# One expert's first weight rows freed in halves, its token gather interleaved row by row, and one convolution to each step of the vector engine

**Profile.** How to read it: one execution, slowest core, us unless ns; L and a number is a source line. 1 busy time by engine, 2 the same in 40 slices (tenths; PEclk the granted TensorE clock), 3 DMA queues, 4 the chain that set the end, 5 groups by cost and what they waited for, 6 DMA issues and landing times.

```text
span 1166.7 us, 16802 instructions
## 1 busy us (share of the span) xinstructions
PE 1102.7 (95%) x7300; PEld 543.6 (47%) x7300; DVE 373.4 (32%) x709; ACT 237.6 (20%) x438; POOL 7.9 (1%) x22
## 2 busy tenths in 40 slices
PE   9999999999999999999999889889898989898996
PEld 7888888874333333333333333333333333333332
DVE  7878975654211122221111111111111111111112
ACT  6687666452000000100000000000000000000002
POOL 0000000010000000000000000000000000000000
PEclk9999999999999998999999999999999999999999
DMA  9756477799999999999999999999999999999996
GB/s 263 289 179 208 162 288 289 267 371 357 429 426 429 429 431 411 429 435 430 429 431 431 434 431 435 431 431 431 433 433 431 431 431 431 431 431 433 430 422 253
DMA packets 46699, 449.14 MB, mean 385 GB/s; under 512 B 6209, under 2 KB 9345, under 8 KB 29954
## 3 DMA queue, kind: packets, MB, share of 16 engines
q1 hardware_dynamic: 46368, 448.23, 92.5%
q10 hardware_dynamic: 290, 0.31, 0.1%
HBM read 446.96 MB, written 1.05 MB: 384 GB/s over the span
## 4 chain that ended last, share of the span: by engine, by line
PE 58%; DMA 36%; DVE 2%; SPq 2%; ACT 1%; issue 1%; DVEq 0%
DMA dn_whole<-in_w_down 33%; PE ps L957 14%; PE ps L898 13%; PE ps L607 7%; PE ps L947 6%; PE ps L612 4%; PE ps L570 4%; PE ps L875 2%; DMA dn_last<-in_w_down 2%; PE ps L576 2%; PE ps L804 1%; PE ps L827 1%; DMA land<-in_w_in 1%; PE ps L866 1%; SPq L387 0%
## 5 line engine op out<-in xcount | busy, mean ns | idle before, releaser
L898 PE MATMUL ps<-gu,xg 128*64 128x512 f32 x1920 | 420.0, 595 | 0.1
L898 PEld LDWEIGHTS ps<-gu,xg 128*64 128x64 f32 x1920 | 135.2, 137 | 272.1 <-issue 265.5
L957 PE MATMUL ps<-dn_whole,actT 128*64 128x512 f32 x672 | 160.0, 632 | 32.2 <-DMA dn_whole<-in_w_down 32.2
L1819 DVE TENSOR_SCALAR g<-ps 128x512 f32<-128x512 f32 x32 | 22.1, 692 | 443.5 <-PE ps L898 436.1
L957 PEld LDWEIGHTS ps<-dn_whole,actT 128*64 128x64 f32 x672 | 49.3, 145 | 141.7 <-issue 94.4
L1382 ACT ACTIVATE act_s<-g 128x512 f32<-128x512 f32 x25 | 15.7, 630 | 443.2 <-DVE g L1819 443.2
L1777 DVE TENSOR_TENSOR xg<-ps,vec 128x512 f32<-128x512 f32 x31 | 21.4, 690 | 175.8 <-PE ps L827 175.8
L1357 ACT ACTIVATE y_hi<-ps,stat 128x512 fp32r<-128x512 f32 x31 | 21.3, 688 | 249.2 <-PE ps L957 164.9
L947 PE MATMUL ps<-dn,actT 128*64 128x512 f32 x320 | 70.8, 594 | 0.1
L570 PE MATMUL ps<-x_both,w_hi 128*128 128x512 f32 x256 | 65.6, 398 | 1.5 <-DVE z_x L1520 0.8
L1472 DVE TENSOR_TENSOR w_lo_rows<-land,w_hi_rows 128x1024 fp32r<-128x1024 f32 x48 | 56.7, 1221 | 19.7 <-ACT w_hi_rows L1167 19.3
(11 more groups left out here) (271 smaller groups left out, 936.4 us busy)
## 6 DMA issues: line engine op xcount, KB each, us to landing
gu<-in_w_gu SPq DMA_DIRECT2D x52, 4096.0 KB, 30.9
dn_whole<-in_w_down SPq DMA_DIRECT2D x21, 4096.0 KB, 20.4
dn<-in_w_down SPq DMA_DIRECT2D x19, 2048.0 KB, 12.4
gu<-in_w_gu SPq DMA_DIRECT2D x15, 2048.0 KB, 13.2
land<-in_w_in SPq DMA_DIRECT2D x13, 2048.0 KB, 8.1
gu<-in_w_gu SPq DMA_DIRECT2D x18, 1024.0 KB, 7.5
land<-in_w_proj_rnn SPq DMA_DIRECT2D x2, 2048.0 KB, 7.8
land<-in_w_proj_attn SPq DMA_DIRECT2D x2, 2048.0 KB, 8.6
```

What stands on the lines that cost most here:

```text
L898: last = mm(ps[64 * h:64 * h + 64, 4 + c, :], xg[:, k * SLOTS:(k + 1) * SLOTS], gu[par][m // 2][:, m % 2 * 2 + r, c * D + h * HALF:c * D + ...
L957: last = mm(ps[64 * h:64 * h + 64, bank, :], actT[:, j // 2, j % 2 * SLOTS:(j % 2 + 1) * SLOTS], dn_whole[:, j, h * HALF:(h + 1) * HALF], ...
```

**Old kernel.**

- median of 3 runs: 1167.76 us (1166.4 to 1169.37)
- the profiled execution: 1168.41 us, its span 1166.7 us
- TensorE (PE) busy: 1102.7 us, 95% of the span
- VectorE (DVE) busy: 373.4 us, 32%
- ScalarE (ACT) busy: 237.6 us, 20%
- moved by DMA: 449.14 MB, 385 GB/s over the span
- mean granted clock of TensorE: 0.985 of full speed

**Reference program.**

```python
def rms_norm(x, g):
    xf = x.astype(jnp.float32)
    y = xf * lax.rsqrt(jnp.mean(xf * xf, axis=-1, keepdims=True) + EPS)
    return (y * g.astype(jnp.float32)).astype(x.dtype)
...
def causal_depthwise_conv(x, w, b):
    s = x.shape[1]
    xp = jnp.pad(x, ((0, 0), (CONV_WIDTH - 1, 0), (0, 0)))
    y = b
    for tap in range(CONV_WIDTH):
        y = y + xp[:, tap:tap + s] * w[tap]
    return y
...
    logits = (xt @ router_w).astype(jnp.float32) + router_b.astype(jnp.float32)
    top_val, top_idx = lax.top_k(logits, TOP_K)
    gates = jax.nn.softmax(top_val, axis=-1)
...
    def expert_block(args):
        xb, e = args
        gu = xb @ w_gu[e] + b_gu[e]
        x_glu = jnp.minimum(gu[:, :D_EXPERT], SWIGLU_LIMIT)
        x_lin = jnp.clip(gu[:, D_EXPERT:], -SWIGLU_LIMIT, SWIGLU_LIMIT)
        act = x_glu * jax.nn.sigmoid(SWIGLU_ALPHA * x_glu) * (x_lin + 1.0)
        return act @ w_down[e] + b_down[e]
...
        z = xn @ w_in[layer]
        rnn_x, rnn_gate, q, k, v, g_rnn, g_attn = jnp.split(z, splits, axis=-1)
...
        hn = rms_norm(x, norm_ffn_g[layer])
        x = x + moe_ffn(hn, router_w[layer], router_b[layer], expert_w_gu[layer], expert_b_gu[layer],
                        expert_w_down[layer], expert_b_down[layer])
    return rms_norm(x, norm_final_g)
```

**Patch.** There are four edits. (1) The first two 2-row groups of expert 0 (its first four rows) are given back in halves: after the matmuls of the lower columns a new semaphore `gu_half_used` counts, and the queue loads the matching half row of expert 2 (512 KB). (2) `gather_row(k + 2)` now stands behind each `up_row(0, k)`, instead of two rows behind the first two products and one behind the next two; on VectorE the instructions for the gate weights move behind `take_row(1)`, and `split_gates` and `choose` stand one `take_row` earlier. (3) `open_y(6, 7)` moves behind the counting products, and `turn_weights(0, 0)` ahead of `up_row(1, 0)`. (4) The convolutions are dealt out one to a step: `conv(3)` to `conv(7)` each stand behind a later step's split, and `gate_input(0)` moves behind step 14.

```diff
+HALVES = 2
...
 def early_marks(e, m):
 
-    loads = {0: 1, 1: 1, 2: 3, 3: 3 if m < SPLIT[1] else 2, 4: 4, N_E - 1: 4 if m < SPLIT[1] else 3}
+    halves = 2 * (m < HALVES)
+    loads = {0: 1, 1: 1, 2: 3 + halves, 3: 3 if m < SPLIT[1] else 2, 4: 4 + halves,
+             N_E - 1: 4 if m < SPLIT[1] else 3}
...
+            def load_half_row(e, m, r, c):
+
+                par = e % 2
+                src = w_gu_rows[e * D:(e + 1) * D, :].rearrange("(p k) n -> p k n", p=P)
+                sp.dma_start(gu[par][m // 2][:, m % 2 * 2 + r, c * D:(c + 1) * D],
+                             src[:, 2 * m + r, c * D:(c + 1) * D]).then_inc(early_landed[par][m], 16)
...
-            for m in range(SPLIT[0]):
+            for m in range(HALVES):
+                sp.wait_ge(gu_half_used, 2 * m + 1)
+                load_half_row(2, m, 0, 0)
+                sp.wait_ge(gu_row_used, m + 1)
+                load_half_row(2, m, 0, 1)
+                sp.wait_ge(gu_half_used, 2 * m + 2)
+                load_half_row(2, m, 1, 0)
+                sp.wait_ge(gu_used, m + 1)
+                load_half_row(2, m, 1, 1)
+            for m in range(HALVES, SPLIT[0]):
...
-            open_y(6, 7)
-
             pe.wait_ge(mask_ready, TT)
...
-            open_y(4, 5, 2)
+            open_y(6, 7, 4, 5, 2)
...
+                    if c == 0 and par == 0 and m < HALVES:
+                        last.then_inc(gu_half_used, 1)
...
                     up_row(0, k)
-                    for n in ((2, 3), (4, 5), (6,), (7,))[k] if k < 4 else ():
-                        gather_row(n)
+                    if k + 2 < KT:
+                        gather_row(k + 2)
                 pe.wait_ge(parts_ready, TT)
                 pe.wait_ge(sel_ready, 2)
                 gather(1)
+                turn_weights(0, 0)
                 pe.wait_ge(gu_read, 2)
                 pe.wait_ge(xg_ready, 2)
                 up_row(1, 0)
-                turn_weights(0, 0)
...
-            for h, js in enumerate(((0,), (1,), (2, 3), (4,), (5,)), start=2):
+            for h in range(2, 7):
                 split_both(h)
-                for j in js:
-                    conv(j)
+                conv(h - 2)
...
             for h in range(7, 9):
                 split_both(h)
-                conv(h - 1)
+                conv(h - 2)
             split_both(9)
-            gate_input(0)
+            conv(KT - 1)
...
             split_both(14)
+            gate_input(0)
             gate_input(1)
...
             take_row(0)
             take_row(1)
+            V.tensor_scalar(negm, m8[:, :, 0], -1.0, None, ALU.mult).then_inc(negm_ready, 1)
+            link(V.tensor_scalar(mask[:, :, :], rep[:, :, 0:N_E], HIGH, None, ALU.is_equal))
             gate_weights()
             dve.wait_ge(gates_ready, 1)
             take_row(2)
+            split_gates()
             take_row(3)
-            split_gates()
-            take_row(4)
             choose(0, 0)
-            for k in range(5, KT):
+            for k in range(4, KT):
                 take_row(k)
```

More of the change, by code:

```diff
@@ L262, in program @@
         gu_used, dn_used, gu_read = sem("gu_used"), sem("dn_used"), sem("gu_read")
-        gu_row_used = sem("gu_row_used")
+        gu_row_used, gu_half_used = sem("gu_row_used"), sem("gu_half_used")
         wT_filled, wT_ready, glu_ready, sig_ready, t_ready, act_ready = (sem(n) for n in (
@@ L1734, in _ @@
             V.tensor_copy(cnt_i[:, :], cmax).then_inc(count_ready, 1)
-            V.tensor_scalar(negm, m8[:, :, 0], -1.0, None, ALU.mult).then_inc(negm_ready, 1)
-            link(V.tensor_scalar(mask[:, :, :], rep[:, :, 0:N_E], HIGH, None, ALU.is_equal))
             def gate_weights():
```

**Outcome.** The edit hardly moved the run time (+0.22%).

The changed kernel takes 1170.25 us (median of 11 runs, 1168.96 to 1171.93), the kernel before 1167.64 us beside it (11 runs, 1166.18 to 1169.49): a ratio of 1.0022 with a 95% interval of 1.0015 to 1.003, or +2.6 us. That is no change by the bound of 0.3%, inside the range, and a little slower, as forecast; the size forecast was +1.4. The profiled execution took 1168.96 us, the lowest of the 11.

A forecast was written before the change was run, and what follows sets the result against it. The weight stream was taken as the clock from 468 us, with TensorE's delay before 464 deciding the end. TensorE's terms, -0.84 - 0.2 + 0.6 + 2.1 - 0.25 = +1.4 us, gave 1169.2 us against 1167.76; range 1165.6 to 1172.4.

The forecast's parts named there:

- the counting products: Counting for expert 0's selection placed ahead of four turnings: -0.2 us for TensorE, between 0 and -0.34.
- The new wait: TensorE waits 2.1 us before gather(1), as two up_row (3.6) cover 5.7 of VectorE's chain behind the last gather_row.
- TensorE's sum: TensorE's total delay over all terms before 464 us: +1.4 us, +0.6 to +2.2, reaching the end one for one.
- moving `turn_weights`: Put into the 0.83 us wait before 283.20, leaving 285.07 where it cost about 0.25: -0.25 us for TensorE.
- The convolutions' term: TensorE's 0.84 us wait before 40.51 disappears: -0.84 us, at most that and at least 0.
- The stream's delay: Weight stream's delay about 0: the halves' earlier start given back in a dry stretch of some 1.8 us before 287.8.
- What carries the delay to the end: TensorE's delay before 464 us moves the end one for one; the stream's counts only beyond TensorE's by 1.64 us.
- the dry place at 464: Weight stream at 464 to 468 us moves 254 GB/s in place of 431, losing 1.64 us, until TensorE releases a load.
- Rival 1: The new wait before gather(1) lowers the clock: +1.7 to +3.4 us, giving 1170.9 to 1172.6; chance 0.22.
- Rival 2: Stream not dry at 464 us if the clock holds at 441: release at 462.5, 1.64 us won, 1166.1; chance 0.25.
- Rival 3: Half-row loads do not overlap: four rows take 36 in place of 10.9 us, time near 1190; chance 0.03.
- Rival 4: The wait before gather(1) is hidden and the change gains: TensorE -0.7 us, time 1167.1; chance 0.08.

The follow-up runs named there:

- weave_only: The kernel before with one edit, a gather_row(k + 2) behind each up_row(0, k): 1170.62 us against 1166.84, ratio 1.0028.
- all_but_weave: The changed kernel with the gathers in the order of before, two rows behind the first two products: 1166.97 us, ratio 0.9996 to the kernel before.
- late_pairs: The changed kernel with gathers as (2), (3), (4, 5), (6, 7), so four up_row stand behind the last gather_row: ratio 1.0003 to the kernel before.
- conv_only: The kernel before with only the convolutions dealt out one to a step: ratio 0.9996 to the kernel before.
- no_halves: The changed kernel with HALVES = 0, whole rows of expert 2 loaded as before: ratio 1.0031 to the kernel before.
- halves_only: The kernel before with only the half rows added, expert 0's first four rows given back in halves: ratio 1.0007 to the kernel before.
- wait_shorter: The changed kernel with gathers behind the first five products as (2), (3), (4), (5), (6, 7): ratio 1.0001 to the kernel before.

**Why the prediction was right, and where it was off.**

- **The new wait**: forecast 2.1 ahead of `gather(1)`, measured 2.20, and shown to be the loss by weave_only, all_but_weave, late_pairs and the two that change its length.
- **TensorE's sum** up to `turn_act`, forecast +1.4: in the profiled pair it is 284.84 - 283.20 = +1.64 at `up_row(1, 0)` and 288.42 - 287.18 = +1.24 at `turn_act`, so moving `turn_weights` gave 0.4 (forecast 0.25). The gathers start 262.05 - 260.92 = 1.13 earlier, 0.88 of it from the head (66.88 against 66.00), so the counting products gave 0.25, forecast 0.2. From there to `gather(1)`, without the wait, TensorE takes 0.58 us longer (282.45 - 2.20 - 260.92 against 280.80 - 262.05), forecast 0.6. For this pair of executions the sum was right; the end of the pair moved by only 0.55 (1168.41 to 1168.96).
- **The convolutions' term was mis-sized as a mean**: -0.84 was read from one execution in which a block of weights had come late for TensorE's pace. In the five profiles it is 0 to 0.84. Without it the sum is +2.2, with the mean of 0.22 it is +2.0; measured +2.6 (1.8 to 3.5). By this estimate it is about half of the miss of 1.2; conv_only, -1.5 to +0.5, can't confirm it. `conv(7)` cost nothing: the gate product that needs it starts at 66.00 without a wait.
- **The stream's delay was wrong**: "about 0" was worked out against the one execution whose stream came late. The issue of expert 3's first row was forecast at about 286.8 and stands at 286.81, and the dry place was forecast. But the stream loses 1.5 us from 250 to 300 against that execution, and 16 GB/s x 50 = 0.8 MB, 1.9 us, against conv_only.
- **What carries the delay to the end was half wrong**: the dry place at 464 lets only TensorE's delay count, but it stands in two profiles of 13. In the others the stream runs on from 300, and I take its own delay to count; no run separates the two. Both delays go with the same wait and have nearly the same size, so that the end came out near is in part luck.
- **Rival 1** (clock): not in the profiles with a wait of 2.20, where the clock is 1.00 from 250 to 300 (the changed kernel, weave_only, no_halves); it is there at 3.47. But each of these three profiles is of the shortest execution of its kernel. Of all their executions 4 of 11, 6 of 11 and 2 of 6 have a granted clock of 0.984 or less and are 1.3, 1.3 and 3.5 us longer in the median than the kernel's others; where in them the clock fell isn't recorded. The kernel before has such executions too, so a fall behind the new wait is neither shown nor ruled out for them and may hold a part of the miss. **Rival 2**: the place at 464 closed in the profiled execution as it says, with the load at 462.55 (it has 462.5), but without the gain: the stream had lost 1.5 us before, where the rival puts its delay at 0. **Rival 3** (halves one after the other, +25 us): no sign in halves_only. **Rival 4** (the change gains): no.

What stays open: whether halves cost up to 1.9 us or nothing (all_but_weave, which has them with the other edits, shows no loss), whether TensorE's delay or the stream's carries the loss to the end, and what part of the last 0.6 us between +2.0 and +2.6 is noise or a lower clock in some executions.

**What to carry to other kernels.**

Interleaving producers one by one moves the last of them back; look at what hangs on the last one (here 5.7 us of VectorE behind it) and count what is left to cover it. Where a stream is fed by released buffers, look at the later releases too: here loads that started sooner brought no gain that shows, since a row further on was given back later. And a term read from one execution should be looked for in other executions of the same code: the 0.84 us wait and the dry place at 464 were both there in the one profile and rare in the rest. The same holds for a profile of the changed kernel: here it was the shortest of 11 executions.

**What the runs showed of the hardware that was not expected.**

The same wait, in the same place, of 1.73 to 1.74 us near 440 was followed by a fall of the clock in four of the eleven profiles that have it (mean over 441 to 449: 0.57 before, 0.50 all_but_weave, 0.83 halves_only, 0.91 wait_shorter) and by 1.00 in the other seven. A wait of 2.20 between short gathers was followed by none in three profiles, one of 3.47 by a fall (0.75 over 284 to 290). In the two profiles in which idle matmuls fill the wait near 440 (0.20 and 0.21 left) the clock is 1.00 there. The length of a wait alone didn't tell which.
